# Seven matmuls into an unused bank between the last groups of sums of a decoder block

### What does this kernel compute?

```python
h = rmsnorm(x, norm_mix_g[l]); proj = h @ w_in[l]
...                                   # causal convolution and attention
x = x + mixed @ w_out[l]
x = x + peer_ffn(rmsnorm(x, norm_ffn_g[l]), ...)
return rmsnorm(x, final_norm_g)

def peer_ffn(x, ...):                 # 8 heads, 16 of 16384 experts for each token and head
    eidx = ...                        # from two top-16 lists of 128 keys
    g = jax.nn.softmax(top_s, axis=-1)
    u = expert_down[eidx]
    act = jax.nn.gelu(jnp.einsum("chkd,cd->chk", u, xc), approximate=False)
    vv = expert_up[eidx]
    return jnp.einsum("chk,chkd->cd", g * act, vv)
```

### What was edited?

TensorE runs five matmuls ahead of the sums of gathers 28 and 29, and two ahead of those of gathers 30 and 31. Each has the 128x128 tile of ones as its weights and 256 columns of `x_cols` as its data, and writes a bank that nothing reads any more. They stand before the wait for `spread_ready` in TensorE's program, wait for nothing and signal nothing.

```diff
--- before.py
+++ after.py
@@ -36,6 +36,7 @@
 GROUP = 2
 AHEAD = 4
 DEPTH = 4
+FILL = {0: 5, GROUP: 2}
 
 EARLY = TOPK // 2
 
@@ -186,7 +187,7 @@
         ffn_T_ps, ffn_sum_ps, wide_ps = bank(5, 0, 2, P), bank(6, 0, 1), psum[:, 0:4, 0:QUARTER]
         query_ps, query_T_ps = [bank(4, 0, 2 * NKEYS), bank(5, 0, 2 * NKEYS)], [bank(6, 0, 2, P), bank(7, 0, 2, P)]
         key_ps = [bank(6, 2 * P, 2, NKEYS), bank(7, 2 * P, 2, NKEYS)]
-        end_ps, end_sum_ps = bank(2, 0, QUARTER), bank(3, 0, 1)
+        end_ps, end_sum_ps, filler_ps = bank(2, 0, QUARTER), bank(3, 0, 1), bank(4, 0, QUARTER)
 
         loaded = [sem(f"loaded{s}") for s in range(HOMES)]
         single_loaded = [sem(f"single_loaded{i}") for i in range(2)]
@@ -877,6 +878,9 @@
             pe.wait_ge(keys_loaded[1], 16)
             score_keys(1)
             for g in range(AHEAD, GATHERS):
+                if g >= GATHERS - 2 * GROUP and g % GROUP == 0:
+                    for i in range(FILL[g - GATHERS + 2 * GROUP]):
+                        pe.matmul(filler_ps, ones[:, :], x_cols[:, 0:QUARTER], start=True, stop=True)
                 sum_up(g)
             pe.wait_ge(end_squared, 1)
             pe.matmul(end_sum_ps, same, end_square, start=True, stop=True).then_inc(end_summed, 1)
```

### Where does the old version spend its time?

How to read it: one execution, slowest core, us unless ns; L and a number is a source line. 1 busy time by engine, 2 the same in 40 slices (tenths; PEclk the granted TensorE clock), 3 DMA queues, 4 the chain that set the end, 5 groups by cost and what they waited for, 6 DMA issues and landing times.

```text
span 193.1 us, 2111 instructions; the slowest of 8 cores (190.8 to 193.1 us)
## 1 busy us (share of the span) xinstructions
PE 101.8 (53%) x826; PEld 52.7 (27%) x826; DVE 86.1 (45%) x213; ACT 39.2 (20%) x71; POOL 49.5 (26%) x43
## 2 busy tenths in 40 slices
PE   0049999999998674590525200755144413442162
PEld 0039997874243231220101100211011100111021
DVE  1165908000024610972533698884525443453551
ACT  2177226203062031013004003010000000000031
POOL 1000540400000000260444233345435252547000
PEclk9999886998899999555765555555555555555555
DMA  5999999999999999999999999999999999999930
GB/s 138 271 304 335 346 333 338 341 344 355 324 345 347 326 347 347 343 339 292 310 336 344 334 350 334 346 350 327 336 343 344 344 343 343 339 348 308 293 156 27
DMA packets 9138, 61.17 MB, mean 317 GB/s; under 512 B 1028, under 2 KB 1156, under 8 KB 2216
## 3 DMA queue, kind: packets, MB, share of 16 engines
q0 software_dynamic: 4896, 33.56, 51.4%
q1 hardware_dynamic: 4232, 27.49, 42.8%
HBM read 60.91 MB, written 0.13 MB: 316 GB/s over the span
## 4 chain that ended last, share of the span: by engine, by line
DMA 64%; PE 25%; issue 4%; DVE 3%; POOL 1%; ACT 1%; SPq 0%; POOLq 0%; DVEq 0%; ACTq 0%
DMA ring<-in_experts,expert 43%; DMA ring<-in_stream 16%; DMA ring<-in_experts,late_rows 6%; PE psum L680 4%; PE psum L695 3%; PE psum L741 2%; PE psum L761 2%; PE psum L742 2%; PE psum L743 2%; PE psum L705 2%; PE psum L704 2%; PE psum L703 2%; DVE ring L633 1%; POOL ring L332 1%; PE psum L724 1%
## 5 line engine op out<-in xcount | busy, mean ns | idle before, releaser
L680 PE MATMUL psum<-ring,spread 128*32 128x256 f32 x256 | 30.3, 622 | 61.7 <-DVE spread L640 61.7
L322 POOL DMA_INDIRECT ring<-in_experts,expert x30 | 36.8, 1227 | 95.8 <-DMA ring<-in_experts,expert 46.6
L633 DVE SCALAR_TENSOR_TENSOR ring<-ring,x_wide 128x1024 f32<-128x1024 f32 x32 | 38.9, 1225 | 35.4 <-DMA ring<-in_experts,expert 34.8
L680 PEld LDWEIGHTS psum<-ring,spread 128*32 128x32 f32 x256 | 9.3, 155 | 82.1 <-DVE spread L640 75.0
L433 ACT ACTIVATE gelu<-dots,stats 128x2 f32<-128x2 f32 x16 | 4.7, 296 | 78.1 <-DVE ring L633 78.1
L680 PE MATMUL psum<-ring,ffn_T 128*32 128x256 f32 x128 | 12.2, 510 | 9.3 <-DMA ring<-in_stream 8.9
L259 POOL TENSOR_TENSOR lo<-ring,hi 128x1024 fp32r<-128x1024 f32 x3 | 7.2, 2394 | 30.1 <-ACT hi L353 30.1
L695 PE MATMUL psum<-h_T,ring 128*128 128x256 f32 x16 | 5.6, 525 | 12.1 <-DMA ring<-in_stream 12.1
L502 DVE TENSOR_REDUCE stats<-psum 128x2 f32<-128x512 f32 x1 | 0.7, 692 | 19.3 <-PE psum L781 19.3
L353 ACT ACTIVATE hi<-ring 128x1024 fp32r<-128x1024 f32 x7 | 7.4, 1052 | 8.4 <-PE psum L705 3.4
L761 PE MATMUL psum<-ring,h_T 128*64 128x512 f32 x32 | 8.4, 633 | 0.0
(11 more groups left out here) (158 smaller groups left out, 143.9 us busy)
## 6 DMA issues: line engine op xcount, KB each, us to landing
ring<-in_stream SPq DMA_DIRECT2D x23, 1024.0 KB, 20.7
x_cols<-in_all_T SPq DMA_DIRECT2D x1, 1038.0 KB, 8.0
squares_keys<-in_keys SPq DMA_DIRECT2D x2, 512.0 KB, 18.0
ring<-in_stream SPq DMA_DIRECT2D x2, 512.0 KB, 18.7
ring<-in_experts,expert POOLq DMA_INDIRECT x30, 11.5
out_x<-x_att SPq DMA_DIRECT2D x1, 128.0 KB, 1.7
mask<-in_hidden SPq DMA_DIRECT2D x1, 64.0 KB, 15.4
ring<-in_experts,late_rows POOLq DMA_INDIRECT x4, 10.6
```

The costliest lines, as they stand in the source:

```text
L322: pool.indirect_dma_start(ring[:, 2 * home(g):2 * home(g) + 2, :].rearrange("p a d -> p (a d)"), None, experts, bass.IndirectOffsetOnAxis( ...
L633: dve.scalar_tensor_tensor(down_of(g), down_of(g), 1.0, x_wide[:, :, :].rearrange("p c n -> p (c n)"), ALU.mult, ALU.mult, accum_out=dots[ ...
L680: done = pe.matmul(target[c * OWN:(c + 1) * OWN, :], left, rows[:, c * QUARTER:(c + 1) * QUARTER], start=start, stop=stop)
```

### What were the times without the change?

| what | value |
|---|---|
| measured time, median of 3 (lowest, highest) | 194.85 us (194.7, 194.87) |
| profiled execution: its own time, its span | 194.94 us, 193.1 us |
| spans of the eight cores | 190.8 to 193.1 us |
| PE busy, PEld busy | 53%, 27% of the span |
| DVE, ACT, POOL busy | 45%, 20%, 26% |
| chain that ended last: DMA, PE | 64%, 25% |
| last matmul of one column at 189.45 | 0.58 us |
| a matmul of one column at 68.14, at the full clock | 0.28 us |
| store issued | 191.01 us |

### What happened to the run time?

The edit hardly moved the run time (-0.27%).

The change made the kernel a little faster: 194.38 us (median of 22 runs, 193.27 to 195.03) against 194.81 us of the kernel before, run beside it (median of 22, 194.28 to 195.42). The medians differ by 0.43 us. The ratio over all runs is 0.9973, 95% interval 0.9961 to 0.9985, so some 0.5 us less, between 0.3 and 0.8 us. The profiled execution took 194.46 us, with spans of 190.3 to 192.7 us over the eight cores.

What follows compares the result with a forecast made beforehand. The end was taken as bound by the last gathered rows, then a short chain with TensorE at half clock. Gains of 0.86 + 0.28 = 1.1 us, taken as 0.9 for early clock falls, gave 193.95 us, range 193.5 to 194.9.

Steps and rivals of the forecast that it cites:

- only the last group and the small matmul can gain: Kernel's end: only the last group, begun at 186.92, and the small matmul behind it lie on the path.
- The price of an extra matmul: Full-width matmul of 256 columns, ahead of the sums: as long as four quarter-width ones, estimated 0.9 us at half clock.
- the clock would rise during the five: Ahead of gathers 28 and 29: over 6 us of gapless work raises the clock between 180.5 and 184.
- the clock would still be up in the last group: Gathers 30 and 31: the full clock stays over 3 us though TensorE is idle for most of them.
- The last group at the full clock: Last group of sums, gathers 30 and 31: 1.07 instead of 1.93 us, a gain of 0.86 us.
- The small matmul: Behind the last group of sums: 0.3 instead of 0.58 us at the full clock, a gain of 0.28 us.
- 0.2 us would pay for the cores where it is not: Last group: where the clock falls before or within it, part is lost; 1.1 us gain taken as 0.9.
- The range: Whole kernel: 193.5 to 194.9 us around 193.95; faster by over 0.2% 0.68, within 0.2% 0.20, slower 0.12.
- The way to the slower side: Clock does not rise: fillers delay the last group by 0.7 us, for 195.5 us; slower overall had chance 0.12.
- gave the rise to the five matmuls and took the two as what runs behind them: Kernel's end: clock rises during the five; the two fillers end near 185.6, over 1 us before the last group is ready.

### Why was the prediction right, and which terms were mis-sized?

The main cause of the measured outcome is TensorE's clock in the last group of sums and the small matmul behind it, a stretch of 3 us. With the extra matmuls the last group of sums, which every core has on its path, took 1.38 us in the mean of eight cores instead of 1.93, and the small matmul behind it 0.50 instead of 0.58. With the same seven instructions cut to 8 columns, so that the clock stayed at half, the last group took 2.00 us in the mean and the ratio to the kernel before was 1.0013 (0.9994 to 1.0032), against 0.9973 (0.9961 to 0.9985) for the full change. In the Trainium skill, TensorE: Matmul & The Clock Gate, section "What's actually happening", it is put so: "the default state is throttled, and activity releases the throttle." The traces here agree: 0.50 throughout the tail before, 1.00 after the added work (core 0, from 184 to 185 us).

Point by point:

- That only the last group and the small matmul can gain, since the rest of the tail waits for the gathered rows, held: the group of gathers 28 and 29 became 0.86 us shorter too (1.07 instead of 1.93), yet the last group began at 185.7 us in the mean of eight cores, as before.
- The price of an extra matmul, estimated at 0.9 us at half clock, held: the five ahead of gathers 28 and 29 took 4.50 us on the core where the clock rose last. At the full clock the two ahead of gathers 30 and 31 took 1.13 us.
- That the clock would rise during the five held on all eight cores, between 3.3 and 6.1 us after the group of 26 and 27 began. Its ground was thinner than it reads. It took from one core that some 3 us of work without a gap were followed by the full clock; in the same profile of the kernel before, all eight cores have that stretch (2.98 to 3.09 us, begun at 87.6 to 91.5), and the clock rose at its end on two of them alone. On core 0, where it began at 89.17, the clock is 0.50 (the third number from the end) in the 4 us that hold its end and what follows:

```profile
92.00:96.00 4.00, 0.39 (x5) 0.13 (x8) 1.46 (x3) 0.29 (x1) 1.54 (x2) 0.50 1.00 295
```

- That the clock would still be up in the last group had a row for half the time only. The one that the prediction read shows the full clock for 3.4 us. With the change the clock rose 3.6 to 7.1 us ahead of the last group, so a stretch of 3.4 us would have ended before it on all eight cores, and without a second rise nothing would have been gained. The clock stayed up for 6.8 us. The prediction showed no row for that, and here it was lucky; what made the stretch longer is open.
- The last group at the full clock was put at 1.07 us. This term was mis-sized: on the six cores where the clock was up throughout it took 1.23 or 1.24 us on four, 1.30 and 1.40 on two, since the up row of gather 31 lands only after the group has begun. With that row left out the group took 1.07 us on eight of eight cores. At half clock the wait had hidden behind the first half of the group: in the kernel before the weight loads for gather 31 begin 0.64 us after the group, and it takes 1.93 us all the same. So the row could have been priced beforehand, and at best 0.69 us are to be had, not 0.86.
- The small matmul was put at 0.3 us and took 0.38 us at the full clock: 0.20 us to be had, not 0.28. The 0.28 us had been read at 68.14, where its weight load begins 0.10 us ahead of it (68.04), behind another matmul; at the end both begin together (188.08 on core 3), after 0.6 us of idle time.
- That the clock would be up through the last group and the small matmul, and that 0.2 us would pay for the cores where it is not, is the step that failed in part. The prediction went from 1.1 to 0.9 us for it. Of what was really to be had, 0.89 us at best, the tail became 0.65 us shorter in the mean of eight cores, and the time of the slowest 0.5 us. On one of the eight cores the clock had fallen before the last group, which took 2.02 us, and on four it fell ahead of the small matmul or within it (0.52 to 0.59 us). In a second profile of the same kernel four of eight cores lost 0.3 to 0.7 us of the last group so. Whether the slowest core gets less than the mean is not shown: 0.65 us lie within the interval of the time (0.3 to 0.8), and the slowest core of the first profile had its last group at 1.24 us.
- The range (193.5 to 194.9) held 194.38 us, and the direction was right; of the expected gain of 0.9 us about half came. The range reached up to the time of the kernel before, so that it held says little. And that 0.9 us nearly equals these 0.89 us is chance: two terms were 0.25 us too high together, and the loss to the clock was put too low.
- The way to the slower side, a clock that does not rise, did not come: in none of the five profiles with the five full-width matmuls ahead of gathers 28 and 29 did it stay down on any core.
- The prediction gave the rise to the five matmuls and took the two as what runs behind them. With the two alone, ahead of gathers 30 and 31, the kernel did as well: ratio 0.9956 (0.9936 to 0.9976) against 0.9962 (0.9945 to 0.9980) for all seven on the same chip. The group of 28 and 29 at half clock and two matmuls make about 4 us without a gap, which end as the last group begins or up to 0.7 us ahead of it. There the clock rose between 1.0 us ahead of the last group and 2.4 us after its start, and all eight small matmuls ran at the full clock. With the five it rises early, mostly 4 to 7 us ahead of the last group, and has time to fall again. The five alone gave 0.9989 (0.9971 to 1.0007), with the last group at half clock on two of eight cores, the slowest among them.

Left open: how much the two add to the five, as 0.9989 and 0.9973 have overlapping intervals. Four extra matmuls in place of the two held the clock through the small matmul on seven of eight cores, but the ratio, 0.9984 (0.9962 to 1.0005), cannot be told from that of the full change.

### What carries over to other kernels?

Where a chain at the end runs on TensorE after idle time at half clock, work without use just ahead of it can pay, if it fits into the wait; here it gave 0.3 to 0.4% of the time. Two matmuls just ahead of the chain did as well as seven, five of them early. The traces speak for a clock that rises as the chain begins, and not many microseconds before; the times of these runs do not prove it. Look at all cores, and before reading a behaviour of the clock from one stretch of one core, look for the same stretch on the others: here the clock rose on two of eight. And before pricing a stage at the full clock, see what lands within it: a wait hidden at half clock comes out at the full one.

### What did the runs show of the hardware?

- Once raised, the clock stayed up while TensorE idled: on core 2 of the kernel after from before 178 to 184.3, the last 1.9 us of it with TensorE idle. In two profiles, of the full change and of the five alone, the stretch was 6.8 us on all sixteen cores; with the two alone it was 3.4 us on all eight, with four in place of two 10.2 us on five of eight and 6.8 on three, and with the full change run again 6.8 on six and 10.2 on two. The Trainium skill, TensorE: Matmul & The Clock Gate, section "What's actually happening", says that the moment of the rise varies from run to run for the same kernel. The cores of one execution here show such a spread: from the start of the group of 26 and 27 to the rise it was 3.3 us on one core and 6.1 on another.
- Five matmuls of 8 columns with full weights kept PE busy for 2.30 us at half clock, 0.46 us each, half the price of 256 columns, and the clock did not rise on any of eight cores though they followed 1.93 us of sums without a gap.
- Sums and five extra matmuls, up to 6.4 us without a gap on core 3, took nothing from the gathers that shows: the DMA share of core 0 was 0.92 and 1.02 in the windows before and during the clock's rise, and the mean over the span was 318 GB/s (317 before).
